# Expert weights fetched in pieces of two ring slots, in a 256-token mixture-of-experts and latent-attention kernel

## The chip, the cores and the metric

One core of one Trainium2 chip. The metric is the device time of one execution in microseconds, lower is better.

## The reference

Float32 throughout. A first block on 256 tokens of width 1024: differential and dilated attention, then an expert-choice feed-forward layer with 16 experts, in which every expert picks 32 tokens:

```
xe = h[ie]                                   # 32 rows picked for this expert
he = silu(xe @ w_gate) * (xe @ w_up)         # 1024 -> 2816, for each of 16 experts
y[ie] += (he @ w_down) * ge                  # 2816 -> 1024
```

Then two layers on the tokens and a second stream of 256 context tokens: latent attention (MLA), an MLP of width 4096 with squared ReLU, neighbourhood attention, and another MLP. The context stream needs its own latent attention, its first MLP, and the keys and values for the neighbourhood attention. All weights are read once from HBM: 792.78 MB, of which the experts are the greater part.

## The kernel before

All large weights go through one ring of 8 slots in SBUF (`SLOTS, SLOT = 8, 3072`: 12 KB per partition and slot). `plan` puts a piece at the next place of a list; place n lies in slot n % 8. SP's queue issues the list strictly in order (`feed`, and `Loop.feed` for the looped experts): before it issues place n it waits until the user of place n − 8 has released the slot, and then starts one DMA that fills it and counts up the slot's semaphore. TensorE waits on that semaphore (`arrived`) before it uses the piece, and counts up another (`released`, `Loop.uses`) after the last matmul that reads it.

An expert has 24 pieces: 16 of gate and up in turn (128 rows of 2816 columns, one row of 11,264 B per partition), then 8 of down (three rows of 1024 per partition, 12,288 B in one run; the eighth has one). `expert_pe` walks through them; I call the work on one of them a step: step i uses piece i, for steps 0 to 15 with 8 matmuls at line 2251 and 8 at line 2256 (each matmul is two in the trace, float32 in two passes, and not every one is recorded apart), for steps 16 to 23 at line 2283. Around them stand the turning of the hidden rows (2263, 2271), the gathering of the next expert's 32 rows as xe (2292) and the scattering of the result (2304). The gains of norm2_g are multiplied in by VectorE when it copies xe out of PSUM (`gathered`).

Experts 0 to 5 and 14, 15 are written out; experts 6 to 13 run in a loop over four pairs (`Loop`). After certain steps the kernel does work for the context stream (`between`): in experts 0 to 5 its latent attention (`CTX_AFTER`), in the looped ones its MLP, in 14 and 15 keys and values (`KEYS_AFTER`, `VALUES_AFTER`). The weights for it are singles in the same ring. In the looped experts `MLP_AFTER = {2: (1, 0), 6: (2, 0), 9: (1, 1), 13: (2, 1)}` says after which step each of the four MLP pieces is planned, and after the same step it is used:

```
pair_srcs.append(lambda m, d=d, i=i: moe_piece(m * 2 + (LEAD + d), i))
if i in MLP_AFTER:
    w, g = MLP_AFTER[i]
    pair_srcs.append(lambda m, w=w, g=2 * d + g: mlp_piece(0, w, m * 4 + g))
```

A first-layer piece (w1) has 1 KB rows and is multiplied at line 2444, a second-layer piece (w2) has 4 KB rows and is multiplied at line 2452. Before expert 0 its first four pieces are loaded into a buffer of their own (`ahead`, `EARLY = 4`), during the first block's attention.

At the start ACT's queue loads bias and norm rows into `vrow`, in two batches; a matmul turns them into the columns `vcol`. VectorE waits for the lambda rows (line 1357) and then copies the first projections out of PSUM; TensorE waits for the second batch (`later_loaded`, line 1275) before the last of them.

Of the kernel before, what the change touches and what calls it, by code (L numbers as in the profile page):

```python
# [16 lines left out]
ALU = mybir.AluOpType  # L17
# [34 lines left out]
V_ADA, V_N1, V_N2, V_C, V_SUB, V_QN, V_KVN, V_BQKV, V_LN, V_NF, V_ALL = 0, 96, 104, 112, 128, 129, 133, 135, 159, 223, 231  # L52
# [68 lines left out]
def build(nc, A):  # L121
    ctx = ExitStack()
    with nc.Block(no_gpsimd_drain=True) as block, ctx:
# [9 lines left out]
        vcol = sb("vcol", [232])  # L133
# [48 lines left out]

        class Loop:
# [3 lines left out]
            def __init__(self, srcs, turns):  # L187
                assert len(srcs) % SLOTS == 0
                self.srcs, self.turns, self.n0, self.used = srcs, turns, len(pieces), {}
                for i in range(len(srcs) * turns):  # L190
                    if i < SLOTS:
                        plan(*srcs[i](0))
                    else:
                        loads[len(pieces) % SLOTS] += 1
                        arrival[len(pieces)] = 16 * loads[len(pieces) % SLOTS]
                        pieces.append(None)

            def arrived(self, pe, m, i):
                pe.wait_ge(slot_loaded[(self.n0 + i) % SLOTS], m * (16 * len(self.srcs) // SLOTS) + arrival[self.n0 + i])
                return self.n0 + i  # L200

            def uses(self, i, s, value, per_turn):

                self.used[i] = (s, value, per_turn)

# [7 lines left out]
            def feed(self, sp):  # L213
# [3 lines left out]
                def load(m, i, after, turn):  # L217
                    s, value, per = self.used[after]
                    src, cols = self.srcs[i](m)
                    dst = slot(self.n0 + i, cols)  # L220
                    if len(src.shape) == 3:
                        dst = dst.rearrange("p (k f) -> p k f", k=src.shape[1])
                    sp.wait_ge(s, turn * per + value)
                    sp.dma_start(dst, src).then_inc(slot_loaded[(self.n0 + i) % SLOTS], 16)
# [12 lines left out]
        def feed(sp, limit=None):  # L237

            while fed[0] < len(pieces) and (limit is None or fed[0] < limit):
                n = fed[0]  # L240
                if pieces[n] is None or (n >= SLOTS and n - SLOTS not in released):
                    return
                if n >= SLOTS:
                    sp.wait_ge(*released[n - SLOTS])
                src, cols = pieces[n]
                dst = slot(n, cols)
# [3 lines left out]
                fed[0] += 1  # L250
# [1003 lines left out]
        def _(pe):  # L1254
# [16 lines left out]
            def beside(k):  # L1271
                if k == 1:
                    for n in (8, 9, 10, 11):
                        run_p.out_of(pe, n)
                    pe.wait_ge(later_loaded, 16 * 9)
                    run_v2.pe(pe)
# [21 lines left out]
        def _(act):  # L1298
# [26 lines left out]
            load_rows(rows[5:], later_loaded)  # L1325
            for i, name in enumerate(("lam_q1", "lam_k1", "lam_q2", "lam_k2")):
# [124 lines left out]
        PIECES = 24  # L1451

        def moe_piece(e, i):

            if i < 2 * KC:
                src = (gate_d, up_d)[i % 2]
                return src[bass.ds(e * D + (i // 2) * P, P), :], D_FF
            c = 3 * (i - 2 * KC)
            n = min(3, FCH - c)
            rows = down_d[bass.ds(e * D_FF, D_FF), :].rearrange("(p c) f -> p c f", p=P)  # L1460
            return rows[:, c:c + n, :], n * D

# [23 lines left out]
        def mlp_piece(layer, w, g):  # L1486

            if w == 1:
# [9 lines left out]
        CTX_AFTER = {(0, 8): ("dq",), (0, 12): ("dkv",), (1, 3): ("uq",), (1, 10): ("ukv",),  # L1498
                     (4, 2): ("o0",), (4, 6): ("o1",), (4, 10): ("o2",)}
        MLP_AFTER = {2: (1, 0), 6: (2, 0), 9: (1, 1), 13: (2, 1)}  # L1500
        ids_c, moe_ids = {}, {}
        EARLY = 4

        def plan_expert(e):
            for i in range(PIECES):
                if e == 0 and i < EARLY:
                    continue
                moe_ids[e, i] = plan(*moe_piece(e, i))
                plan_mla(ids_c, *CTX_AFTER.get((e, i), ()))
                for after, which in ((KEYS_AFTER, 1), (VALUES_AFTER, 2)):  # L1510
                    if (e, i) in after:
                        name = after[e, i]
                        r = int(name[2])
                        ids_c[name] = plan(A["na_w_qkv_2"][0, 2 * r * P:2 * (r + 1) * P, D * which:D * (which + 1)]
                                           .rearrange("(k p) f -> p k f", p=P), 2 * D)
# [4 lines left out]
        for d in range(2):  # L1520
            for i in range(PIECES):
                pair_at[d, i] = len(pair_srcs)
                pair_srcs.append(lambda m, d=d, i=i: moe_piece(m * 2 + (LEAD + d), i))
                if i in MLP_AFTER:
                    w, g = MLP_AFTER[i]
                    pair_at[d, "mlp", i] = len(pair_srcs)
                    pair_srcs.append(lambda m, w=w, g=2 * d + g: mlp_piece(0, w, m * 4 + g))
# [54 lines left out]
        ahead = sb("first_expert", [EARLY, D_FF], mid)  # L1582
# [53 lines left out]
        def gather_mms(chosen, lo):  # L1636

            return [((P, lo + c * CAP, lo + c * CAP + CAP), h[:, t, c * P:(c + 1) * P], chosen(t), t == 0, t == NT - 1, False, None)
                    for c in range(KC) for t in range(NT)]

        def gathered(bank):
            gain = vcol[:, V_N2:V_N2 + KC].rearrange("p (c o) -> p c o", o=1).to_broadcast([P, KC, CAP])
            return nc.vector.tensor_tensor(xe[:, :, :], bank[:, 0:KC * CAP].rearrange("p (c s) -> p c s", c=KC), gain, ALU.mult)

        def first_gathered(bank):
            gain = vcol[:, V_N2:V_N2 + KC].rearrange("p (q b o) -> p q b o", b=2, o=1).to_broadcast([P, 4, 2, CAP])
            return nc.vector.tensor_tensor(xe[:, :, :].rearrange("p (q b) s -> p q b s", b=2),
                                           bank[:, 0:KC * CAP].rearrange("p (b q s) -> p q b s", b=2, q=4), gain, ALU.mult)
# [5 lines left out]
        run_g = Run([Job([((P, b * P, b * P + P), picked[:, b * P:b * P + P], ident, True, True, True, None) for b in range(2)],  # L1654
# [584 lines left out]
        GATE, REST, UP = 0, 1, 2  # L2239

        def expert_pe(pe, e, piece, used, between):
# [3 lines left out]
            for i in range(2 * KC):  # L2245
                k, up = divmod(i, 2)
                if i < 2:
                    pe.wait_ge(e_add, e * 2 + (i + 1))
# [4 lines left out]
                for j in range(4):  # L2253

                    two = w[:, :, 16 + 2 * min(j, 2):18 + 2 * min(j, 2)]
                    last = nc.tensor.matmul(ps[32 * j:32 * j + 32, REST, 256 * up:256 * up + 256], xe[:, k, :], two,  # L2256
# [9 lines left out]
            for i in range(2 * KC, PIECES):  # L2266
                w = piece(i)
                if i == 2 * KC + 3:
                    pe.wait_ge(e_h, e * 2 + 2)
                    for n in range(2):  # L2270
                        last = nc.tensor.transpose(ps[:, REST, P * n:P * n + P], hg[:, 512 + n:768:2], ident)  # L2271
# [36 lines left out]
        def expert_act(act, e, beside=None):  # L2308
            act.wait_ge(moe_used, e * PIECES + 2 * KC)
            nc.scalar.activation(eg[:, 0:512], ps[:, 0, :], ACT.Tanh, scale=0.5).then_inc(e_exp, 1)  # L2310
            nc.scalar.activation(eg[:, 512:768], ps[:, REST, 0:256], ACT.Tanh, scale=0.5).then_inc(e_exp, 1)
# [7 lines left out]
        def expert_dve(dve, e, beside=None):  # L2319
            for n, (lo, hi, gate, up) in enumerate(((0, 512, ps[:, GATE, :], ps[:, UP, :]),  # L2320
                                                    (512, 768, ps[:, REST, 0:256], ps[:, REST, 256:512]))):
# [6 lines left out]
            nc.vector.tensor_scalar(hgT[:, 512:768], ps[:, REST, 0:256], 0.5, None, ALU.mult).then_inc(e_trV, 1)  # L2328
# [13 lines left out]
        def _(pe):  # L2342
# [67 lines left out]
            def straight(e):  # L2410
                def piece(i):
                    if (e, i) not in moe_ids:
                        pe.wait_ge(ahead_loaded[i], 16)
                        return ahead[:, i, :]
                    arrived(pe, moe_ids[e, i])
# [882 lines left out]
```

## Time and profile before

| | us |
|---|---|
| median of 3 runs | 2396.52 (2392.99 to 2400.0) |
| the profiled execution, its own time | 2396.87 |
| its span, first to last instruction | 2394.8 |
| TensorE (PE) busy | 2148.3 |
| VectorE (DVE) busy | 730.2 |
| ScalarE (ACT) busy | 230.2 |

The time is that of the device; the span leaves out what lies before the first and after the last instruction. PE is the matmul part of TensorE and PEld its weight loads; SPq and ACTq are the queues from which DMAs are issued. A row of a timeline gives start, duration, engine, line, operation, what it writes and reads, how many instructions are merged in it, and in brackets how long the engine was idle before and what it waited for.

### The profile page before, as it was taken

To read this page: it belongs to the slowest core of one execution; us is meant where nothing else is said; L and a number is where in the kernel's file an instruction comes from. 1 tells how busy PE (TensorE), PEld (TensorE's weight loads), DVE (VectorE), ACT (ScalarE), POOL (GpSimd) and SP (SyncE) were. 2 spreads that over 40 slices of the span, in tenths; PEclk is the share of its full clock that TensorE was granted. 3 is DMA by queue.
4 is the path that set the end of the run, shared out by engine and by line. 5 is a ranking of instruction groups with operands and counts; after the bars stand their busy time and mean duration, and the time that the engine had idled before them with its cause. 6 is when DMAs were issued, how large, how long until landed. Compare 5 with 4: busy or idle time off the path is not lost.

```text
span 2394.8 us, 30192 instructions
## 1 busy us (share of the span) xinstructions
PE 2148.3 (90%) x12970; PEld 1171.1 (49%) x12970; DVE 730.2 (30%) x1537; ACT 230.2 (10%) x539; POOL 52.3 (2%) x117
## 2 busy tenths in 40 slices
PE   8999998889878888889888886998999999989998
PEld 7544353343324334334333342534669946746953
DVE  1242111211300100100100103011347867575876
ACT  1231110000100000000000000001320000160000
POOL 0000000000000000000000000000000003000000
PEclk9999999999899999999999999998999999999999
DMA  8899999999999999999999999999509456334550
GB/s 322 324 421 383 400 408 424 424 424 422 425 424 413 420 419 412 420 420 410 421 420 409 421 418 423 421 415 370 207 18 285 169 211 227 125 93 138 174 193 35
DMA packets 160387, 796.88 MB, mean 333 GB/s; under 512 B 15523, under 2 KB 79754, under 8 KB 107202
## 3 DMA queue, kind: packets, MB, share of 16 engines
q1 hardware_dynamic: 150792, 783.43, 81.5%
q10 hardware_dynamic: 9466, 11.53, 1.5%
q8 instruction: 106, 1.74, 0.3%
q14 instruction: 23, 0.19, 0.0%
HBM read 792.78 MB, written 7.19 MB: 334 GB/s over the span
## 4 chain that ended last, share of the span: by engine, by line
PE 63%; DMA 29%; DVE 5%; issue 1%; ACT 1%; SPq 0%; ACTq 0%; DVEq 0%
DMA ring<-in_mlp_w 12%; PE ps L293 10%; PE ps L2797 8%; DMA ring<-in_w_down 8%; PE ps L326 7%; PE ps L2808 7%; PE ps L2283 5%; PE ps L2452 5%; PE ps L2251 5%; DMA ring<-in_w_gate 3%; PE ps L2256 3%; DMA ring<-in_w_up 3%; PE ps L2304 2%; PE ps L2814 2%; PE ps L421 1%
## 5 line engine op out<-in xcount | busy, mean ns | idle before, releaser
L2251 PE MATMUL ps<-ring,xe 128*32 128x512 f32 x2016 | 286.2, 635 | 71.4 <-DMA ring<-in_w_up 32.2
L2283 PE MATMUL ps<-ring,expert_work 128*32 128x512 f32 x1408 | 255.5, 692 | 34.8 <-DMA ring<-in_w_down 23.6
L2256 PE MATMUL ps<-ring,xe 128*32 128x256 f32 x2016 | 197.3, 460 | 0.0
L2283 PEld LDWEIGHTS ps<-ring,expert_work 128*32 128x32 f32 x1408 | 62.9, 121 | 188.7 <-issue 122.9
L2256 PEld LDWEIGHTS ps<-ring,xe 128*32 128x32 f32 x2016 | 70.1, 110 | 164.3 <-issue 164.3
L2251 PEld LDWEIGHTS ps<-ring,xe 128*32 128x32 f32 x2016 | 56.0, 112 | 182.6 <-issue 55.6
L2444 PE MATMUL ps<-hT,ring 128*128 128x256 f32 x512 | 114.8, 383 | 15.1 <-DMA ring<-in_mlp_w 15.1
L2452 PE MATMUL ps<-ring,c_qT 128*128 128x512 f32 x256 | 114.1, 599 | 12.8 <-DMA ring<-in_mlp_w 12.8
L2444 PEld LDWEIGHTS ps<-hT,ring 128*128 128x128 f32 x512 | 96.1, 190 | 37.3 <-DMA ring<-in_mlp_w 23.4
L2564 DVE TENSOR_TENSOR c_qT<-c_qT 128x512 f32<-128x512 f32 x16 | 11.1, 693 | 336.7 <-ACT c_qT L2514 336.7
L2324 DVE SCALAR_TENSOR_TENSOR expert_work<-expert_work,ps 128x512 f32<-128x512 f32 (+1 forms) x32 | 17.6, 549 | 237.2 <-ACT expert_work L2310 237.2
L326 PE MATMUL ps<-hT,ring 128*128 128x256 f32 x384 | 85.9, 386 | 1.8 <-DMA ring<-in_na_w_qkv 1.1
L2452 PEld LDWEIGHTS ps<-ring,c_qT 128*128 128x128 f32 x256 | 47.4, 190 | 76.2 <-issue 76.2
L326 PEld LDWEIGHTS ps<-hT,ring 128*128 128x128 f32 x384 | 74.0, 194 | 15.1 <-issue 4.0
L2304 PE MATMUL ps<-expert_work,gs 128*128 128x512 f32 x128 | 61.2, 623 | 17.8 <-DVE expert_work L2335 17.8
L2328 DVE TENSOR_SCALAR expert_work<-ps 128x256 f32<-128x256 f32 x16 | 6.8, 425 | 217.4 <-PE ps L2271 217.4
L2292 PEld LDWEIGHTS ps<-chosen,h 128*128 128x128 f32 x512 | 60.7, 198 | 13.7 <-issue 13.6
L2292 PE MATMUL ps<-chosen,h 128*128 128x32 f32 x512 | 62.3, 282 | 0.0
L2797 PE MATMUL ps<-mlp_x_tokens,ring 128*128 128x128 f32 x512 | 59.8, 275 | 0.0
L2797 PE MATMUL ps<-mlp_n_tokens,ring 128*128 128x128 f32 x512 | 59.8, 275 | 0.0
L2797 PEld LDWEIGHTS ps<-mlp_x_tokens,ring 128*128 128x128 f32 x512 | 58.5, 192 | 0.0
L2797 PEld LDWEIGHTS ps<-mlp_n_tokens,ring 128*128 128x128 f32 x512 | 58.5, 192 | 0.0
(569 smaller groups left out, 2639.6 us busy)
## 6 DMA issues: line engine op xcount, KB each, us to landing
ring<-in_w_gate SPq DMA_DIRECT2D x126, 1408.0 KB, 19.4
ring<-in_w_up SPq DMA_DIRECT2D x126, 1408.0 KB, 20.1
ring<-in_w_down SPq DMA_DIRECT2D x112, 1536.0 KB, 23.4
ring<-in_mlp_w SPq DMA_DIRECT2D x96, 1024.0 KB, 8.0
ring<-in_ada_w SPq DMA_DIRECT2D x32, 1536.0 KB, 10.3
ring<-in_na_w_qkv SPq DMA_DIRECT2D x20, 1024.0 KB, 13.4
ring<-in_w_in SPq DMA_DIRECT2D x8, 1536.0 KB, 18.5
ring<-in_w_down SPq DMA_DIRECT2D x16, 512.0 KB, 23.4
```

The lines of the kernel that those rows point to most:

```text
L293: last = nc.tensor.matmul(bank[0:rows, lo:hi], lhsT, rhs, start=start, stop=stop)
L326: last = nc.tensor.matmul(self.part(i), lhsT, rhs, start=(k == 0 and i % self.per == 0), stop=(k == depth - 1), skip_group_check=True)
L2251: nc.tensor.matmul(ps[32 * j:32 * j + 32, UP if up else GATE, :], xe[:, k, :], w[:, :, 4 * j:4 * j + 4], start=(k == 0), stop=(k == KC - 1))
L2256: last = nc.tensor.matmul(ps[32 * j:32 * j + 32, REST, 256 * up:256 * up + 256], xe[:, k, :], two, start=(k == 0 and not up), stop=(k == K ...
L2283: last = nc.tensor.matmul(ps[32 * j:32 * j + 32, GATE if half else UP, :], hgT[:, at:at + 32], w[:, (c - c0) * D + 512 * half:(c - c0) * D ...
L2292: nc.tensor.matmul(ps[:, 3, lo:hi], lhsT, rhs, start=start, stop=stop)
L2304: last = nc.tensor.matmul(ps[:, 2 * t + half, :], gs[:, t * P:(t + 1) * P], ye[:, 512 * half:512 * half + 512], start=True, stop=True)
L2444: last = nc.tensor.matmul(ps[:, 3, S * fc:S * fc + S], w1[:, k, fc * P:(fc + 1) * P], buf["hT"][:, k, :], start=(k == 0), stop=(k == KC - 1))
L2452: last = nc.tensor.matmul(ps[:, CB[2 * t + half], :], m_h1[:, g, S * fc + t * P:S * fc + (t + 1) * P], w2[:, fc, 512 * half:512 * half + 512],
L2797: last = nc.tensor.matmul(ps[:, bank + b, at * P:at * P + P], lhs[:, k, :], rhs[:, k, :], start=(k == 0), stop=(k == 3), skip_group_check= ...
L2808: return nc.tensor.matmul(ps[:, BANK[n], :], lhs, rhs, start=(g == 0), stop=(g == FAST - 1), skip_group_check=True)
L2814: last = nc.tensor.matmul(ps[:, LATE_BANK[t, half], :], h1(g)[:, fc, t * P:(t + 1) * P], w2[:, fc, 512 * half:512 * half + 512], start=(g ...
```

## The change

An expert's pieces become 12 wide ones (u0 to u11) of two ring slots each: u0, u2, u4, u6 are gate, u1, u3, u5, u7 up, with two neighbouring rows of the matrix per partition (22,528 B in one run); u8 to u11 are down with six rows per partition (24,576 B in one run), the last with four. One DMA fills both slots, one semaphore tells that it has landed, and both slots are released after the second half's step: u3, for instance, is used in steps 6 and 7, u6 in steps 12 and 13. A wide piece begins at an even slot; where the list is at an odd place, a place is left out (`GAP`). The matmuls of a step keep number and shape; their order is now gate, gate, up, up. Since a partition holds rows 2p and 2p + 1, the rows of xe are taken in that order: the gather reads every second column of h, and the gains come from a second copy of norm2_g in that order (`V_N2R`), loaded by two more DMAs on ACT's queue that read every second element.

The context's singles are planned in new places, mostly two at a time, and used after nearly the same steps as before. In a looped expert the ring's order is

```
u0 u1 w1 w2 u2 u3 u4 w1' w2' u5 u6 u7 u8 u9 u10 u11
```

(w1, w2 for group 0, w1', w2' for group 1). w1 is used after step 3, w2 after step 7, w1' after step 9, w2' after step 13.

```diff
+        def both_slots(n, cols):
+            s = n % SLOTS
+            return ring[:, s:s + 2, :].rearrange("p a b -> p (a b)")[:, 0:cols]
...
                 def load(m, i, after, turn):
-                    s, value, per = self.used[after]
+                    if self.srcs[i] == REST:
+                        return
+                    two = i + 1 < n and self.srcs[i + 1] == REST
                     src, cols = self.srcs[i](m)
-                    dst = slot(self.n0 + i, cols)
+                    dst = both_slots(self.n0 + i, cols) if two else slot(self.n0 + i, cols)
...
+                    s, value, per = self.used[after + 1 if two else after]
                     sp.wait_ge(s, turn * per + value)
                     sp.dma_start(dst, src).then_inc(slot_loaded[(self.n0 + i) % SLOTS], 16)
...
+            for r in range(2):
+                act.dma_start(vrow[V_N2R % P + 4 * r:V_N2R % P + 4 * r + 4, V_N2R // P, :],
+                              A["norm2_g"].rearrange("l (j p r) -> r (l j) p", p=P, r=2)[r],
+                              allow_slow_non_contiguous=True).then_inc(later_loaded, 16)
...
+        def moe_piece(e, u):
+
+            if u < KC:
+                src = (gate_d, up_d)[u % 2]
+                return src[bass.ds(e * D + (u // 2) * 2 * P, 2 * P), :].rearrange("(p r) f -> p (r f)", r=2), 2 * D_FF
+            c = 6 * (u - KC)
+            n = min(6, FCH - c)
             rows = down_d[bass.ds(e * D_FF, D_FF), :].rearrange("(p c) f -> p c f", p=P)
             return rows[:, c:c + n, :], n * D
...
-        CTX_AFTER = {(0, 8): ("dq",), (0, 12): ("dkv",), (1, 3): ("uq",), (1, 10): ("ukv",),
-                     (4, 2): ("o0",), (4, 6): ("o1",), (4, 10): ("o2",)}
-        MLP_AFTER = {2: (1, 0), 6: (2, 0), 9: (1, 1), 13: (2, 1)}
+        CTX_LOADED = {(0, 4): ("dq",), (0, 6): ("dkv",), (1, 1): ("uq",), (1, 5): ("ukv",), (4, 1): ("o0", "o1"), (4, 5): ("o2",)}
+        NA_LOADED = {(14, 5): (1, 0), (14, 8): (1, 2), (15, 1): (2, 0), (15, 4): (2, 2)}
+        MLP_LOADED = {1: 0, 4: 1}
+        MLP_AFTER = {3: (1, 0), 7: (2, 0), 9: (1, 1), 13: (2, 1)}
...
-        EARLY = 4
+        EARLY = 2
...
+            for u in range(WIDE):
+                pair_at[d, u] = len(pair_srcs)
+                pair_srcs += [lambda m, d=d, u=u: moe_piece(m * 2 + (LEAD + d), u), REST]
+                if u in MLP_LOADED:
+                    g = MLP_LOADED[u]
+                    for w in (1, 2):
+                        pair_at[d, "mlp", w, g] = len(pair_srcs)
+                        pair_srcs.append(lambda m, w=w, g=2 * d + g: mlp_piece(0, w, m * 4 + g))
...
-            return [((P, lo + c * CAP, lo + c * CAP + CAP), h[:, t, c * P:(c + 1) * P], chosen(t), t == 0, t == NT - 1, False, None)
-                    for c in range(KC) for t in range(NT)]
+            return [((P, lo + c * CAP, lo + c * CAP + CAP), h[:, t, 2 * P * (c // 2) + c % 2:2 * P * (c // 2) + 2 * P:2], chosen(t),
+                     t == 0, t == NT - 1, False, None) for c in range(KC) for t in range(NT)]
...
-                k, up = divmod(i, 2)
+                k, up = 2 * (i // 4) + i % 2, (i % 4) // 2
...
                     def piece(i):
-                        return slot(pairs.arrived(pe, m, pair_at[d, i]), SLOT)
+                        return moe_step(both_slots(pairs.arrived(pe, m, pair_at[d, i // 2]), 2 * SLOT), i)
 
                     def used(i):
-                        pairs.uses(pair_at[d, i], moe_used, (LEAD + d) * PIECES + i + 1, 2 * PIECES)
+                        if i % 2:
+                            pairs.uses(pair_at[d, i // 2], moe_used, (LEAD + d) * PIECES + i + 1, 2 * PIECES)
```

In `expert_pe` the wait before the first up step moves from step 1 to step 2, and the context parts of experts 0 to 5, 14 and 15 stay after the steps after which they stood.

## Rows read from the trace of the kernel before

**Rows 1.** Page: busy TensorE, and GB/s in 40 slices of 60 us.
```profile
PE 2148.3 (90%) x12970; PEld 1171.1 (49%) x12970; DVE 730.2 (30%) x1537; ACT 230.2 (10%) x539; POOL 52.3 (2%) x117
...
GB/s 322 324 421 383 400 408 424 424 424 422 425 424 413 420 419 412 420 420 410 421 420 409 421 418 423 421 415 370 207 18 285 169 211 227 125 93 138 174 193 35
```
**Rows 2.** Windows: us, busy per engine (count), granted clock, DMA share, GB/s.
```profile
220.00:260.00 40.00, 40.00 (x240) 18.68 (x236) 3.17 (x6) 3.11 (x6) 0.00 (x0) 1.00 0.91 364
...
717.60:810.00 92.40, 78.56 (x489) 35.43 (x490) 7.74 (x12) 3.26 (x6) 1.29 (x5) 0.98 1.01 417
...
1655.00:2394.00 739.00, 712.62 (x4024) 492.45 (x4024) 479.66 (x996) 99.20 (x234) 31.33 (x32) 0.99 0.47 160
```
**Rows 3.** DMA view, 652 to 680 us (expert 5): packets, MB, share of 16 engines.
```profile
DMA packets 1184, 11.89 MB, mean 425 GB/s; under 512 B 129, under 2 KB 129, under 8 KB 129
...
q1 hardware_dynamic: 1183, 11.87, 100.6%
```
**Rows 4.** DMA view, 2195 to 2225 us (first layer of the last MLP).
```profile
DMA packets 5389, 5.46 MB, mean 182 GB/s; under 512 B 96, under 2 KB 5386, under 8 KB 5386
...
q1 hardware_dynamic: 5386, 5.42, 57.3%
```
**Rows 5.** Timeline of TensorE, end of expert 5.
```profile
679.24 1.12 PE L2251 MATMUL ps<-ring,xe 128*32 128x512 f32 x8 [1.67 <-DMA ring<-in_w_up]
...
682.63 1.11 PE L2251 MATMUL ps<-ring,xe 128*32 128x512 f32 x8 [1.68 <-DMA ring<-in_w_gate]
...
709.71 1.92 PE L2283 MATMUL ps<-ring,expert_work 128*32 128x512 f32 x12 [1.78 <-DMA ring<-in_w_down]
...
713.41 3.16 PE L2283 MATMUL ps<-ring,expert_work 128*32 128x512 f32 x16 [1.78 <-DMA ring<-in_w_down]
717.46 3.67 PE L2304 MATMUL ps<-expert_work,gs 128*128 128x512 f32 x8 [0.89 <-DVE expert_work L2335]
```
**Rows 6.** Timeline of TensorE in the looped expert 8.
```profile
910.48 1.94 PE L2251 MATMUL ps<-ring,xe 128*32 128x512 f32 x8 [3.02 <-issue]
...
924.68 1.15 PE L2251 MATMUL ps<-ring,xe 128*32 128x512 f32 x8
...
926.20 1.13 PE L2251 MATMUL ps<-ring,xe 128*32 128x512 f32 x8
...
943.37 7.17 PE L2444 MATMUL ps<-hT,ring 128*128 128x256 f32 x32 [0.71 <-DMA ring<-in_mlp_w]
...
959.57 7.13 PE L2452 MATMUL ps<-ring,c_qT 128*128 128x512 f32 x16 [0.92 <-DMA ring<-in_mlp_w]
...
996.19 3.67 PE L2304 MATMUL ps<-expert_work,gs 128*128 128x512 f32 x8 [0.87 <-DVE expert_work L2335]
```
**Rows 7.** Windows, same columns as rows 2: the first steps of expert 8.
```profile
909.60:916.20 6.60, 5.72 (x36) 1.80 (x40) 0.00 (x0) 0.00 (x0) 0.00 (x0) 0.50 1.04 414
```
**Rows 8.** Timeline of TensorE: context parts in experts 4 and 14.
```profile
572.64 10.57 PE L326 MATMUL ps<-ring,c_qT 128*128 128x512 f32 x24
...
1535.09 7.17 PE L326 MATMUL ps<-hT,ring 128*128 128x256 f32 x32
```
**Rows 9.** DMA issues: count, KB each, median us from issue to landing.
```profile
ring<-in_w_gate SPq DMA_DIRECT2D x126, 1408.0 KB, 19.4
...
ring<-in_na_w_o SPq DMA_DIRECT2D x4, 1024.0 KB, 4.7
...
out<-x SPq DMA_DIRECT2D x1, 512.0 KB, 2.7
```
**Rows 10.** Timeline of VectorE and of ScalarE at the start.
```profile
41.90 0.29 DVE L1359 TENSOR_TENSOR probsT<-probsT 128x128 f32<-128x128 f32 x1 [26.95 <-DMA probsT<-in_lam_k]
...
66.31 0.66 ACT L487 ACTIVATE qkT<-ps 128x256 f32<-128x256 f32 x2 [23.56 <-PE ps L326]
```
**Rows 11.** Line 1559, the stores of the gates, element by element.
```profile
DMA to landing us min/median/max: 13.4/22.9/54.9
```
**Rows 12.** Lines 2263 and 2292, weight loads: ns min/median/max.
```profile
L2263 PEld LDWEIGHTS ps<-cst,expert_work x64: 196/212/231, 263.0 to 1622.8; 128*128 128x128 f32 x64
...
L2292 PEld LDWEIGHTS ps<-chosen,h x512: 186/192/334, 269.7 to 1634.4; 128*128 128x128 f32 x171
```

More of the change, by code:

```diff
@@ L181, in plan, with plan_wide, wide @@
             return n
+        REST, GAP = "second slot of a wide piece", "slot left out"
+        def plan_wide(src, cols):
+            if len(pieces) % 2:
+                pieces.append(GAP)
+            n = plan(src, cols)
+            pieces.append(REST)
+            return n
+        def wide(n):
+            return n + 1 < len(pieces) and pieces[n + 1] == REST
+        def both_slots(n, cols):
+            s = n % SLOTS
+            return ring[:, s:s + 2, :].rearrange("p a b -> p (a b)")[:, 0:cols]
         class Loop:
@@ L204, in uses @@
                 self.used[i] = (s, value, per_turn)
+                if i + 1 < len(self.srcs) and self.srcs[i + 1] == REST:
+                    self.used[i + 1] = (s, value, per_turn)
             def end(self):
@@ L240, in feed @@
                 n = fed[0]
-                if pieces[n] is None or (n >= SLOTS and n - SLOTS not in released):
+                two = wide(n)
+                if pieces[n] is None or (n >= SLOTS and n - SLOTS not in released) \
+                        or (two and n >= SLOTS and n - SLOTS + 1 not in released):
                     return
+                if pieces[n] == GAP:
+                    released[n] = released[n - SLOTS]
+                    fed[0] += 1
+                    continue
                 if n >= SLOTS:
                     sp.wait_ge(*released[n - SLOTS])
+                    if two and released[n - SLOTS + 1] != released[n - SLOTS]:
+                        sp.wait_ge(*released[n - SLOTS + 1])
                 src, cols = pieces[n]
-                dst = slot(n, cols)
+                dst = both_slots(n, cols) if two else slot(n, cols)
                 if len(src.shape) == 3:
@@ L249, in feed @@
                 sp.dma_start(dst, src).then_inc(slot_loaded[n % SLOTS], 16)
-                fed[0] += 1
+                fed[0] += 2 if two else 1
         def arrived(pe, n):
@@ L2255, in expert_pe @@
                     two = w[:, :, 16 + 2 * min(j, 2):18 + 2 * min(j, 2)]
-                    last = nc.tensor.matmul(ps[32 * j:32 * j + 32, REST, 256 * up:256 * up + 256], xe[:, k, :], two,
+                    last = nc.tensor.matmul(ps[32 * j:32 * j + 32, SIDE, 256 * up:256 * up + 256], xe[:, k, :], two,
                                             start=(k == 0 and not up), stop=(k == KC - 1), skip_group_check=True)
@@ L2411, in piece @@
                 def piece(i):
[L2412 to L2415, printed above, removed]
-                    return slot(moe_ids[e, i], SLOT)
+                    u = i // 2
+                    if (e, u) not in moe_ids:
+                        pe.wait_ge(ahead_loaded[u], 16)
+                        return moe_step(ahead[:, u, :], i)
+                    arrived(pe, moe_ids[e, u])
+                    return moe_step(both_slots(moe_ids[e, u], 2 * SLOT), i)
                 def used(i):
-                    if (e, i) in moe_ids:
-                        released[moe_ids[e, i]] = (moe_used, e * PIECES + i + 1)
+                    if (e, i // 2) in moe_ids and i % 2:
+                        n = moe_ids[e, i // 2]
+                        released[n] = released[n + 1] = (moe_used, e * PIECES + i + 1)
                 expert_pe(pe, e, piece, used, lambda i: context(e, i))
@@ L2456, in mlp_part @@
                         last.then_inc(c_used, 1)
-                        pairs.uses(pair_at[d, "mlp", i], c_used, 4 * d + 2 * g + w, 8)
+                        pairs.uses(pair_at[d, "mlp", w, g], c_used, 4 * d + 2 * g + w, 8)
                     expert_pe(pe, m * 2 + (LEAD + d), piece, used, mlp_part)
```

103 lines of the change are left out of this document (54 added, 49 removed).

## The prediction

> **What bounds the kernel now.** I read the page first, then the windows by stretch, the DMA view of single stretches, and the timelines of TensorE and of SP's queue. The page shows TensorE busy 90% and DMA at 400 to 425 GB/s in most of the first 27 of 40 slices [rows 1]. The windows tell which of the two sets the time: in the experts' stretches the 16 DMA engines are busy for 1.01 of the time (packets overlap a little, so the share passes 1) while TensorE has 78.6 of 92.4 us [rows 2]. So from about 80 us to the last expert at 1655 us a microsecond in which DMA moves nothing is a microsecond of the span; the reader should look for such moments. After 1655 us the share is 0.47, DMA no longer decides, and the change touches nothing there. In expert 5 TensorE simply follows the landings: gate and up pieces 3.39 us apart (679.24 to 682.63), down pieces 3.70 (709.71 to 713.41) [rows 5]. Three looped experts take 996.19 − 717.46 = 278.7 us, 92.9 each [rows 5, 6], against 16 x 3.39 + 7 x 3.70 + 1.2 = 81.3 for an expert's own pieces, so the four context pieces cost 11.6 us.
>
> **What longer rows save.** Per expert and engine, gate and up go from 16 x 8 to 8 x 8 row packets, down from 8 x 8 to 4 x 8: 96 fewer. In 652 to 680 us 1054 row packets of 11 to 12 KB and 129 tiny ones take 1.006 x 28 x 16 = 451 us of engine time, 0.427 us each [rows 3]; in a stretch of 1 KB packets, 5290 take 0.573 x 30 x 16 = 275 us, 0.052 each [rows 4]. A line through both leaves 0.014 us per packet whatever its size; that a down piece costs 3.70/3.39 = 1.09 of a gate piece, exactly its bytes, leaves nothing. I take 0.010: 1.0 us per expert (bounds 0 and 1.4), 16 us in 16 experts. A wide gate or up piece then occupies DMA for 6.7 us, a wide down piece 7.3, the last one (four chunks) 4.9.
>
> Here a rule speaks for the change: the Trainium skill (DMA: Bandwidth & Descriptors, "Anatomy of one DMA" and "Rules for kernel authors") says to merge transfers, as each pays about 2.0 us besides its bytes. The change removes 12 issues per expert, 192 in all, so by that rule as an estimate up to 384 us would go. The trace disagrees: pieces land 3.39 us apart at 424 GB/s, with no such gap, because several are in flight.
>
> **What the new order costs.** SP issues pieces strictly in order, each after the slot eight places earlier is free. Before, a context piece stands directly behind the expert piece after which it is used, so slots come free in the order in which SP asks for them. Now singles come in twos, to keep wide pieces on even slots. In a looped expert the ring's order is u0, u1, w1, w2, u2, u3, u4, w1', w2', u5, u6, u7, u8 and so on, but TensorE uses w2 only after u3 and w2' only after u6. Two places starve DMA.
>
> First, w2' needs w2's slot. When u3 has landed, TensorE still has two steps and w2's products before that slot is free. A step takes 1.52 us (924.68 to 926.20), w2's products 7.13 (959.57) [rows 6]. From release to landing of a lone transfer there are 2.7 us for 512 KB and 4.7 for 1024 KB, of which at 424 GB/s 1.2 and 2.5 are data [rows 9]: 1.5 to 2.2 us beside the data; I take 2.0. So DMA must live 3.0 + 7.1 + 2.0 = 12.1 us on what is already issued: u4 (6.7) and w1' (64 packets per engine of 0.052: 3.3), together 10.0. It stands idle 2.1 us. In SP's queue u5, u6 and u7 wait behind w2', though the slots of u5 are free.
>
> Second, u8 needs both slots of w1' and w2'. When u6 has landed, the same 12.1 us pass, and only u7 (6.7) is under way: idle 5.4 us. Late next is the down part: u8 lands some 9 us after w2' is done, and TensorE waits for it.
>
> I followed one expert from landing to landing: TensorE has caught up before u3 and before u6 (after w1, 7.17 us [rows 6], it waits for u2), so both waits start at the landing; nothing later wins the time back, since DMA is full in between. Sum per looped expert: −1.0 + 2.1 + 5.4 = +6.5 us.
>
> The clock can add to it. Steps now come in pairs with some 3.7 us of nothing between them. After 3.02 us without a matmul the granted clock is 0.50, the 1.2 GHz level [rows 6, 7], and the same eight matmuls take 1.94 us instead of 1.15: a step of about 2.6 and two steps 2.1 us longer [rows 6]. If both places start at the lower level, an expert loses 4.2 us more: +10.7. A shorter gap leaves the clock up, so I take halfway: 8.6 us, 69 us in eight experts (bounds 8 x 6.5 = 52 and 8 x 10.7 = 86).
>
> The other eight experts save 8 us and lose some of the same kind. Expert 4: o0 and o1 stand together behind u1, o1 is used after step 6, and u5 needs its slot: 1.5 + 10.6 [rows 8] + 2.0 − 6.7 (u4) = 7.4. Expert 14: nk3 is used after step 20, and the next expert's u0 needs its slot: 1.9 + 7.2 [rows 8] + 2.0 − 4.9 = 6.2; nk1 gives 0.8 or less; expert 15 about 0 to 2. Experts 0 and 1 run context parts of 9 to 14 us in the middle of a wide piece, whose two slots are then held; DMA already dips there to 0.91 [rows 2]. That costs between nothing and one wide piece at two places, 0 to 13 us; I take 6. Together +21 − 8 = +13 (bounds +6 and +29, the saving 0 in the upper one).
>
> **Edits that cost about nothing.** Strided columns for the gather's weights: TensorE's loads for line 2263 read every fourth column and take 212 ns, those of line 2292 read neighbours, 192 [rows 12]; 32 loads per expert at 0 to 20 ns are 0.6 us at most, in the down part where TensorE waits for pieces. The four-dimensional gain on VectorE and the other order of gate and up change no count of instructions. Half of SP's issues: SP mostly waits for slots, so nothing. Two loads of norm2_g with single elements on ACT's queue ahead of the lambda rows: VectorE waits for those until 41.90, and ScalarE needs its next bank only at 66.31 [rows 10]. Elements of 4 bytes are slow beside full queues (the gate stores, 1024 elements each, land after 13.4 to 54.9 us [rows 11]); the new ones are 512 each, but from four partitions, perhaps on few engines. A landing up to 23 us later is hidden; beyond that VectorE, ScalarE's evacuations and then the ada pieces are late. Bounds 0 and 10 us; I take 0, because the queues empty after 44 us.
>
> **The sum.** 2396.9 (the profiled execution; the median of the runs, 2396.5, is 0.4 lower) + 69 + 13 = 2479 us.
>
> **The rivals.** *Faster*: DMA never starves, and only the shorter packet list counts: 2397 − 16 = 2381. For it speaks that a piece now lands 19.4 us after its issue [rows 9], so there is a queue; against it that this queue is made of slots asked for in the order of their release, while the new order leaves one wide piece or one and a single. It decides from the point where more than 12.1 us of transfers are already issued when u3, and when u6, has landed. The merging rule of the Trainium skill (DMA: Bandwidth & Descriptors, "Rules for kernel authors") points this way too. *No change*: idle of 1 us per looped expert balances the saving: 2397. *Rows cut as before*: the long rows go out in the old packets; the stalls stay and the saving goes: 2479 + 16 = 2495. *TensorE becomes the bound*: the lower clock holds through most steps; 78.6 us of work plus 16 x 1.0 for steps and some 10 for the down part plus 8 us of waits is about 113 us per looped expert, 20 more than now: 2397 + 160 + 13 = 2570. Against it: the context products, 7 us each four times per expert, bring the clock back.
>
> **Chances.** Starved DMA as summed 0.70, faster 0.12, no change 0.04, rows cut 0.06, TensorE the bound 0.08. The likeliest case alone goes from 2396.9 + 52 + 6 − 14 (8 for 0.5 us less latency at the 16 places, 6 for 0.4 us more saving in 16 experts) = 2441 to 2396.9 + 86 + 29 + 8 (no saving in the looped experts) = 2520; with the cut rows it holds nearly 0.75, so I reach to 2432 and 2525 and leave the faster case and the longest one out. Slower by over 0.3% (7 us, about what a measurement of this kernel tells from no change) 0.84, within 0.04, faster 0.12.
>
> **What the profile after would show.** In looped experts: DMA's share under 1, about 0.92; two gaps per expert, after w1' and after u7; SP's issue of w2' right behind the last product of w2, and that of u8 behind w2'; the time from issue to landing of w2' and u8 far under 20 us; periods near 101 us instead of 92.9. In stretches with full queues packets per megabyte halve and GB/s rises by about 1%. The granted clock falls more often. Wrong would be: a share of 1.01 throughout; gaps elsewhere, above all before 220 us; or TensorE waiting for nothing while DMA idles, in which case its work and not the order of slots is the bound.

## The result, and the profile after

The median after is 2530.41 us (2522.67 to 2534.12, 6 runs) against 2396.60 for the kernel before on the same chip: 1.0556 times [1.0545, 1.0568], 134 us slower. Sign and places were forecast, the size was not: 82 us were forecast, and the time lies 5 us above the range. The profiled execution took 2529.17 us.

The page after: span, busy time and count of the engines, granted clock and GB/s in 40 slices, groups of instructions, and DMA issues (count, KB each, median us to landing).

```profile
span 2527.1 us, 29815 instructions
...
PE 2175.9 (86%) x12970; PEld 1182.5 (47%) x12970; DVE 729.7 (29%) x1537; ACT 230.3 (9%) x539; POOL 52.4 (2%) x117
...
PEclk9999989999988989889899898999999999999999
...
GB/s 298 367 422 327 427 346 428 430 425 360 431 424 329 389 367 386 378 331 376 367 388 361 328 395 359 426 326 422 288 131 143 229 197 185 225 76 125 167 184 49
...
L2308 PE MATMUL ps<-ring,xe 128*32 128x512 f32 x2016 | 314.0, 693 | 168.3 <-DMA ring<-in_w_up 107.4
...
L2349 PEld LDWEIGHTS ps<-chosen,h 128*128 128x128 f32 x512 | 62.4, 198 | 13.0 <-issue 13.0
...
ring<-in_w_gate SPq DMA_DIRECT2D x63, 2816.0 KB, 20.0
...
ring<-in_mlp_w SPq DMA_DIRECT2D x96, 1024.0 KB, 5.7
...
ring<-in_w_down SPq DMA_DIRECT2D x48, 3072.0 KB, 18.4
```

TensorE's work has hardly grown (2175.9 us against 2148.3 [rows 1]) while the span grew by 132. The GB/s line shows the place: before it stood above 400 in nearly every slice up to the last expert [rows 1]; now slices near 430 stand among others of 328 to 395. To split the loss by stretch I took the start of the scatter (line 2361, was 2304) of experts 5, 13 and 15. TensorE's timeline after, those three with parts of experts 7 and 8 between them:

```profile
735.81 3.67 PE L2361 MATMUL ps<-expert_work,gs 128*128 128x512 f32 x8 [0.89 <-DVE expert_work L2392]
...
899.99 1.94 PE L2308 MATMUL ps<-ring,xe 128*32 128x512 f32 x8 [3.48 <-DMA ring<-in_w_gate]
...
975.74 1.16 PE L2308 MATMUL ps<-ring,xe 128*32 128x512 f32 x8 [3.33 <-DMA ring<-in_w_up]
...
978.92 7.13 PE L2512 MATMUL ps<-ring,c_qT 128*128 128x512 f32 x16
...
1006.08 1.16 PE L2308 MATMUL ps<-ring,xe 128*32 128x512 f32 x8 [3.48 <-DMA ring<-in_w_gate]
...
1009.30 7.13 PE L2512 MATMUL ps<-ring,c_qT 128*128 128x512 f32 x16
...
1026.88 6.06 PE L2340 MATMUL ps<-ring,expert_work 128*32 128x512 f32 x24 [4.30 <-DMA ring<-in_w_down]
...
1581.86 3.67 PE L2361 MATMUL ps<-expert_work,gs 128*128 128x512 f32 x8 [0.91 <-DVE expert_work L2392]
...
1779.52 3.67 PE L2361 MATMUL ps<-expert_work,gs 128*128 128x512 f32 x8 [0.94 <-DVE expert_work L2392]
```

The same scatter before, of experts 13 and 15 (that of expert 5 is in [rows 5]):

```profile
1462.99 3.67 PE L2304 MATMUL ps<-expert_work,gs 128*128 128x512 f32 x8 [0.88 <-DVE expert_work L2335]
...
1647.66 3.67 PE L2304 MATMUL ps<-expert_work,gs 128*128 128x512 f32 x8 [0.89 <-DVE expert_work L2335]
```

| stretch, us | before | after | more | forecast |
|---|---|---|---|---|
| start to the end of expert 5 | 717.46 [rows 5] | 735.81 | +18.4 | with experts 14, 15: +13 |
| eight looped experts | 745.5 | 846.1 | +100.5 | +69 |
| experts 14, 15 | 184.7 | 197.7 | +13.0 | see above |
| the rest | 747.14 | 747.58 | +0.4 | 0 |

The windows after (columns as in [rows 2]): the looped experts, experts 14 and 15, a stretch with full queues, and the two places of expert 7.

```profile
735.80:1576.00 840.20, 652.86 (x3879) 295.40 (x3882) 61.20 (x95) 25.48 (x47) 10.36 (x40) 0.91 0.88 367
1576.00:1779.50 203.50, 168.98 (x1040) 77.21 (x1033) 35.84 (x56) 12.03 (x22) 1.29 (x5) 0.94 0.94 393
640.00:700.00 60.00, 48.43 (x354) 19.83 (x352) 18.16 (x27) 5.92 (x10) 0.77 (x3) 0.93 1.01 431
877.20:882.20 5.00, 5.00 (x32) 1.72 (x34) 0.00 (x0) 0.00 (x0) 0.00 (x0) 1.00 0.28 53
904.80:914.00 9.20, 9.20 (x43) 3.70 (x39) 0.00 (x0) 0.00 (x0) 0.00 (x0) 0.96 0.17 43
```

The loss is idle DMA: in the looped experts the share is 0.88 where it was 1.01 [rows 2], and the rate 367 GB/s. In the last two windows TensorE is busy all the time while DMA has almost nothing to do; that is not a shortage of bandwidth but of issued transfers. SP's queue in expert 8 shows why (time, duration; the first row is the issue of w2', that of w1' was at 968.10):

```profile
986.23 0.38 SPq L255 DMA_DIRECT2D ring<-in_mlp_w  x1
986.80 0.34 SPq L255 DMA_DIRECT2D ring<-in_w_up  x1
987.39 0.35 SPq L255 DMA_DIRECT2D ring<-in_w_gate  x1
989.31 0.33 SPq L255 DMA_DIRECT2D ring<-in_w_up  x1
1016.62 3.58 SPq L255 DMA_DIRECT2D ring<-in_w_down  x4
```

The products of w2 end at 978.92 + 7.13 = 986.05, w2' goes out at 986.23 and u5, u6 and u7 right behind it. The products of w2' end at 1016.43, and u8 goes out at 1016.62.

### The profile page after: what moved, and what is told of

Read it like the earlier page. It is cut to its first block, busy times and chain, and to the rows that moved or that the text cites. A ratio compares the mean times of both kernels' runs of the same rounds, so it can differ in the third digit from the quotient of the medians.

```text
span 2527.1 us, 29815 instructions
## 1 busy us (share of the span) xinstructions
PE 2175.9 (86%) x12970; PEld 1182.5 (47%) x12970; DVE 729.7 (29%) x1537; ACT 230.3 (9%) x539; POOL 52.4 (2%) x117
## 2 busy tenths in 40 slices
DMA packets 133769, 796.86 MB, mean 315 GB/s; under 512 B 13483, under 2 KB 77714, under 8 KB 103114
## 4 chain that ended last, share of the span: by engine, by line
PE 59%; DMA 32%; DVE 4%; SPq 2%; issue 1%; ACT 1%; ACTq 0%; DVEq 0%
DMA ring<-in_w_up 11%; DMA ring<-in_w_down 10%; PE ps L332 10%; DMA ring<-in_w_gate 9%; PE ps L2857 8%; PE ps L2868 6%; PE ps L365 6%; PE ps L2308 5%; PE ps L2512 5%; PE ps L2340 4%; PE ps L2313 3%; SPq L255 2%; PE ps L2874 2%; PE ps L460 1%; PE ps L2361 1%
## 5 line engine op out<-in xcount | busy, mean ns | idle before, releaser
L2308 PE MATMUL ps<-ring,xe 128*32 128x512 f32 x2016 | 314.0, 693 | 168.3 <-DMA ring<-in_w_up 107.4
L2340 PE MATMUL ps<-ring,expert_work 128*32 128x512 f32 x1408 | 242.7, 692 | 66.9 <-DMA ring<-in_w_down 63.5
L2313 PE MATMUL ps<-ring,xe 128*32 128x256 f32 x2016 | 207.2, 482 | 0.0
L2308 PEld LDWEIGHTS ps<-ring,xe 128*32 128x32 f32 x2016 | 60.8, 119 | 281.8 <-issue 114.1
L2313 PEld LDWEIGHTS ps<-ring,xe 128*32 128x32 f32 x2016 | 74.7, 118 | 187.1 <-issue 187.1
L2349 PEld LDWEIGHTS ps<-chosen,h 128*128 128x128 f32 x512 | 62.4, 198 | 13.0 <-issue 13.0
## 6 DMA issues: line engine op xcount, KB each, us to landing
ring<-in_w_down SPq DMA_DIRECT2D x48, 3072.0 KB, 18.4
```

The source lines that it names most:

```text
L2308: nc.tensor.matmul(ps[32 * j:32 * j + 32, UP if up else GATE, :], xe[:, k, :], w[:, :, 4 * j:4 * j + 4], start=(k == 0), stop=(k == KC - 1))
L2313: last = nc.tensor.matmul(ps[32 * j:32 * j + 32, SIDE, 256 * up:256 * up + 256], xe[:, k, :], two, start=(k == 0 and not up), stop=(k == K ...
L2340: last = nc.tensor.matmul(ps[32 * j:32 * j + 32, GATE if half else UP, :], hgT[:, at:at + 32], w[:, (c - c0) * D + 512 * half:(c - c0) * D ...
L2349: nc.tensor.matmul(ps[:, 3, lo:hi], lhsT, rhs, start=start, stop=stop)
```

## The experiments

The theory: SP issues strictly in order, the new list asks for slots in another order than they come free, and pieces of two slots leave little issued meanwhile. Rival A: long rows or wide pieces are slow in themselves. Rival B: TensorE, with two steps per landing and a lower clock, is the bound. In all tables the ratio is to the kernel before, run beside.

**The order of use alone.** Nothing but the steps after which the singles are used changes: the wide pieces and the ring's order stay. In the first kernel w2 and w2' follow right after the next piece's first step, in the second only w2 does.

```diff
-        MLP_AFTER = {3: (1, 0), 7: (2, 0), 9: (1, 1), 13: (2, 1)}
+        MLP_AFTER = {3: (1, 0), 4: (2, 0), 9: (1, 1), 10: (2, 1)}   # first kernel
+        MLP_AFTER = {3: (1, 0), 4: (2, 0), 9: (1, 1), 13: (2, 1)}   # second kernel
```

> The changed kernel, but in the looped experts the second-layer pieces w2 and w2' are used after steps 4 and 10 instead of 7 and 13; wide pieces and the ring's order stay. Starved slots (SP's in-order wait for w2's slot leaves DMA without work): both gaps of the looped experts close, which in the profile after are about 5.0 and 8.1 us, 8 x 13.1 = 105 us in all: 2530 - 105 = 2425 us. Rival (the wide transfers themselves, or a clock that falls between wide pieces, make the loop slower, wherever w2 is used): within 20 us of 2530.

> As the kernel with both pieces moved, but only w2 is used early (after step 4); w2' stays after step 13. Starved slots: only the gap before w2' closes, 8 x 5.0 = 40 us: 2490 us, and the gap before u8 stays at 7 to 9 us. Rival (wide transfers or the clock): 2520 to 2530 us.

| | us | ratio |
|---|---|---|
| both gaps | 2423.74 (2421.79 to 2426.66) | 1.0118 [1.0101, 1.0135] |
| the first only | 2476.86 (2474.68 to 2484.34) | 1.0350 [1.0329, 1.0371] |

Windows of the first kernel, looped experts:

```profile
750.00:1480.00 730.00, 622.66 (x3852) 285.25 (x3850) 64.39 (x100) 27.36 (x49) 10.37 (x40) 0.96 1.00 419
```

Windows of the second, its remaining gap:

```profile
791.50:799.80 8.30, 8.30 (x39) 3.28 (x41) 0.00 (x0) 0.00 (x0) 0.00 (x0) 1.00 0.25 82
```

The same wide pieces at 1.00 and 419 GB/s: rival A falls, and with it B, since TensorE has the same products. Each place went where it was addressed: 107 us for both, 54 for the first and 53 for the second by the medians (105, 49 and 56 by the ratios). The second gap is shorter in the second kernel than after the change (a mean of 7.0 us over the experts against 8.1, by the packets), so closing the first gave more than the 40 expected.

**The other experts.** The same idea for experts 0, 1, 4, 14 and 15, on top of the first kernel; and then two keys and one list place moved once more.

```diff
-        KEYS_AFTER = {(14, 11): "nk0", (14, 14): "nk1", (14, 17): "nk2", (14, 20): "nk3"}
+        KEYS_AFTER = {(14, 11): "nk0", (14, 12): "nk1", (14, 17): "nk2", (14, 18): "nk3"}  # third kernel
+        KEYS_AFTER = {(14, 11): "nk0", (14, 12): "nk1", (14, 15): "nk2", (14, 16): "nk3"}  # fourth
-        VALUES_AFTER = {(15, 2): "nv0", (15, 5): "nv1", (15, 8): "nv2", (15, 11): "nv3"}
+        VALUES_AFTER = {(15, 3): "nv0", (15, 4): "nv1", (15, 9): "nv2", (15, 10): "nv3"}
-        NA_LOADED = {(14, 5): (1, 0), (14, 8): (1, 2), (15, 1): (2, 0), (15, 4): (2, 2)}
+        NA_LOADED = {(14, 5): (1, 0), (14, 7): (1, 2), (15, 1): (2, 0), (15, 4): (2, 2)}   # fourth
...
-                elif at == (0, 8):
+                elif at == (0, 9):
                     lat.pe_down(pe, 0, NT)
-                elif at == (0, 12):
+                elif at == (0, 13):
...
-                elif at == (1, 10):
+                elif at == (1, 11):
...
-                elif at == (4, 6):
+                elif at == (4, 3):
...
-                elif at == (4, 10):
+                elif at == (4, 11):
```

> As the kernel with w2 and w2' moved, and in experts 0, 1, 4, 14 and 15 the context parts moved so that each single is used at the end of the wide piece before or in the first half of the next (o1 after step 3, nk1 after 12, nk3 after 18, nv1 after 4, nv3 after 10; dq, dkv, ukv after the second half of their wide piece). Starved slots: of the 45 us of gaps outside the looped experts some 30 go as well: 2425 - 30 = 2395 us, and as DMA needs some 15 us less for longer rows it could come out a little under the kernel before. Rival: 2500 us or more.

> As the kernel with all singles early, and in expert 14 nk2 and nk3 are planned after u7 instead of u8 and used after steps 15 and 16. Starved slots: the last gap of that kernel beyond those of the kernel before (6 us at 1542 to 1550 us) closes: 2399 - 6 = 2393 us, 4 us or 0.15% under the kernel before. Rival (what wide pieces save is lost elsewhere, so no order of the singles beats the kernel before): 2396 us or more.

| | us | ratio |
|---|---|---|
| third | 2399.34 (2396.93 to 2402.20) | 1.0018 [1.0008, 1.0027] |
| fourth | 2394.90 (2392.31 to 2403.22) | 0.9999 [0.9990, 1.0009] |

The other experts had cost 24 us of the 134, and the last two keys 4; the third kernel came out 4 us above the time expected. With all of it mended the wide pieces are as fast as the kernel before and no faster: the 0.15% under it that was expected of the fourth lies just outside the interval, and level, its rival, lies inside. TensorE's timeline of the fourth kernel, scatters of experts 6 and 13:

```profile
810.17 3.67 PE L2361 MATMUL ps<-expert_work,gs 128*128 128x512 f32 x8 [0.92 <-DVE expert_work L2392]
...
1459.17 3.67 PE L2361 MATMUL ps<-expert_work,gs 128*128 128x512 f32 x8 [0.92 <-DVE expert_work L2392]
```

That is 649.0 / 7 = 92.7 us an expert, 93.2 before: in the looped experts, where DMA now stands for 4 us in all, the wide pieces do pay, by half a microsecond.

**The order without the width.** The kernel before, narrow pieces, with w1 and w2 planned together and used after the same steps as in the changed kernel.

```diff
-        MLP_AFTER = {2: (1, 0), 6: (2, 0), 9: (1, 1), 13: (2, 1)}
+        MLP_LOADED = {3: 0, 9: 1}
+        MLP_AFTER = {3: (1, 0), 7: (2, 0), 9: (1, 1), 13: (2, 1)}
...
-                if i in MLP_AFTER:
-                    w, g = MLP_AFTER[i]
-                    pair_at[d, "mlp", i] = len(pair_srcs)
-                    pair_srcs.append(lambda m, w=w, g=2 * d + g: mlp_piece(0, w, m * 4 + g))
+                if i in MLP_LOADED:
+                    g = MLP_LOADED[i]
+                    for w in (1, 2):
+                        pair_at[d, "mlp", w, g] = len(pair_srcs)
+                        pair_srcs.append(lambda m, w=w, g=2 * d + g: mlp_piece(0, w, m * 4 + g))
...
```

> The kernel before with its narrow pieces; in the looped experts alone w1 and w2 are planned together, after pieces 3 and 9, and used after steps 3, 7, 9 and 13, as in the change. Starved slots: the same two gaps without any wide piece, one step shorter each, since a piece of one slot lands by itself: 1.5 + 7.1 + 4.1 - 10.1 = 2.6 us and 5.9 us per expert, 68 us: 2465 us, up to 2482 with the lower clock. Rival (wide transfers or the clock between wide pieces): 2397 us.

It took 2434.11 us (2430.78 to 2435.51), 1.0156 [1.0140, 1.0173]: 38 us, not 68. Windows of the two places in one expert:

```profile
754.00:759.80 5.80, 5.80 (x33) 2.12 (x35) 0.00 (x0) 0.00 (x0) 0.00 (x0) 1.00 0.37 107
786.20:788.50 2.30, 2.30 (x23) 0.76 (x26) 0.00 (x0) 0.00 (x0) 0.00 (x0) 1.00 0.46 102
```

The expectation was wrong at the second place. Behind w2' the next piece after u7's two halves is the first down piece, and narrow it needs the slot of w1' alone; it goes out early and gives DMA 3.7 us more. The gaps, 3.0 and 1.5 us on average, make 4.5 x 8 = 36 us, nearly all of the loss. So the order alone starves DMA, and the width makes it nearly three times as bad: looped experts lose 37 us by the order and 100 by both.

**The second place by its width.** The changed kernel with the down part of the looped experts in eight narrow pieces.

```diff
+                if u >= KC:
+                    for i in (2 * u, 2 * u + 1):
+                        pair_at[d, "down", i] = len(pair_srcs)
+                        pair_srcs.append(lambda m, d=d, i=i: down_piece(m * 2 + (LEAD + d), i))
+                    continue
                 pair_at[d, u] = len(pair_srcs)
...
```

> The changed kernel, but in the looped experts the down part comes again in eight narrow pieces; gate, up, w1, w2 and their places stay. Starved slots with coupled pairs (a wide u8 needs the slots of w1' and of w2', though w1' has long been used): the first narrow down piece needs w1's slot alone and goes out early, 3.7 us of work more for DMA, so the second gap shrinks from 8.1 to about 4.4 us: 8 x 3.7 = 30 us less, some 2 us lost for shorter rows: 2503 us. Rival (the second gap comes from TensorE's clock or from late landings of wide pieces alone): 2525 to 2535 us.

It took 2505.15 us (2494.80 to 2506.69), 1.0455 [1.0439, 1.0470], 25 us less than the changed kernel. Windows of the two places in one expert, and SP's issue of its first down piece:

```profile
870.00:874.80 4.80, 4.80 (x31) 1.83 (x33) 0.00 (x0) 0.00 (x0) 0.00 (x0) 1.00 0.19 44
900.80:906.80 6.00, 6.00 (x31) 2.30 (x33) 0.00 (x0) 0.00 (x0) 0.00 (x0) 1.00 0.17 33
...
883.25 0.33 SPq L255 DMA_DIRECT2D ring<-in_w_down  x1
```

The first gap stays, the second falls from 8.1 to about 4.5 us on average. The first down piece, for which the slot of w1' is enough (the expectation says w1), goes out long before the second place; the wide u8 waits for both slots of w1' and w2' because it has two.

**TensorE's time between landing and release.** The changed kernel with one of the two inner slices of w2's products left out in the looped experts, so that w2's result is only partly computed.

```diff
-                                    for fc in range(2):
+                                    for fc in range(1):
```

> The changed kernel with half of the second-layer products of the context MLP left out in the looped experts (one of the two inner slices), so the part after steps 7 and 13 takes 3.6 instead of 7.1 us; nothing else moves. Starved slots: TensorE's time from landing to release is on DMA's path, both gaps shrink by 3.55 us each: 8 x 7.1 = 57 us less, 2473 us. Rival (DMA stalls for a reason of its own, TensorE has slack): 2525 us or more.

It took 2476.35 us (2474.77 and 2477.92), 1.0332 [1.0314, 1.0350], 54 us less. Windows of the two places in one expert:

```profile
870.00:872.50 2.50, 2.50 (x23) 0.78 (x25) 0.00 (x0) 0.00 (x0) 0.00 (x0) 1.00 0.61 118
895.50:901.00 5.50, 5.50 (x28) 2.10 (x32) 0.00 (x0) 0.00 (x0) 0.00 (x0) 1.00 0.27 71
```

About 3.6 us of products less at 16 places are 57 us; 54 came back. At these places nearly every microsecond that TensorE takes before it releases the slot is a microsecond in which DMA stands.

**The long rows by themselves.** The fourth kernel with each wide piece fetched by two DMAs, one row (or three) per partition each: slots, semaphores and order are the same, the packets are those of before (161,131 against 133,769 in the whole execution), and there are 190 issues more.

```diff
+        def two_halves(sp, dst, src, loaded):
+            at = 3 if len(src.shape) == 3 else D_FF
+            for lo, hi in ((0, at), (at, src.shape[1])):
+                if len(src.shape) == 3:
+                    sp.dma_start(dst[:, lo:hi, :], src[:, lo:hi, :]).then_inc(loaded, 16)
+                else:
+                    sp.dma_start(dst[:, lo:hi], src[:, lo:hi]).then_inc(loaded, 16)
...
-                    sp.dma_start(dst, src).then_inc(slot_loaded[(self.n0 + i) % SLOTS], 16)
+                    if two:
+                        two_halves(sp, dst, src, slot_loaded[(self.n0 + i) % SLOTS])
...
```

> As the kernel with the keys early, but every wide piece comes in two DMAs of one half each (rows of 11 and 12 KB again, twice the packets and twice the issues for expert pieces), into the same two slots and on the same semaphore. The price of a packet from the rows of before, 0.010 us besides its bytes: 16 experts x 1.0 us = 16 us more than the kernel with the keys early, bounds 0 and 22: 2409 us. Rival by the rule of a fixed 2 us per transfer: up to 2 us x 192 = 384 us more.

It took 2404.97 us (2399.42 to 2408.49), 1.0034 [1.0024, 1.0044]: 10 us more than the fourth kernel by the medians, 8 by the ratios, and 5 to 12 with their intervals. DMA view of this kernel in a stretch with full queues:

```profile
DMA packets 2481, 25.48 MB, mean 425 GB/s; under 512 B 277, under 2 KB 277, under 8 KB 277
```

The same view of the changed kernel:

```profile
DMA packets 1321, 25.85 MB, mean 431 GB/s; under 512 B 144, under 2 KB 144, under 8 KB 144
```

This kernel fetches in the packets of before and holds slots in pairs, and it is 8 us slower than before (2404.97 − 2396.65). So the long rows, together with 190 issues less, give 8 to 10 us, and the rest of the change (the pairs of slots, the places of the singles and the smaller edits) takes about 8. No run separates the parts of this rest, nor the rows from the issues. That is how the fourth kernel comes out level. That nothing in this direction beats the kernel before isn't shown: the fourth still has gaps of 4.5 us and less in the experts around the loop, which I didn't try to close (the kernel before has two of them too, of 4.0 and 1.8 us).

## Why the prediction was right in sign and short in size

**Right: the bound and the places.** DMA idles after w1' and after u7, in every looped expert, w2' is issued 0.2 us behind the last product of w2 and u8 0.2 us behind that of w2', and the order of use alone brings 107 us back. The faster case needed 12.1 us of transfers already issued, and the packets show 8.0 us at the first place and 4.7 at the second.

**Right: the 12.1 us.** From the landing of u3 (975.74) to packets in strength again (988.0) are 12.3 us; from that of u6 (1006.08) to 1018.2, 12.1. Two steps, the products and about 2.0 us from release to packets were the right terms; the first packets come 1.1 to 1.2 us after the release. (Times of packets are read from the trace packet by packet.)

**Wrong: "DMA must live 12.1 us on what is already issued: u4 (6.7) and w1' (3.3), together 10.0", and at the second place u7 (6.7).** The step takes it that none of this has been moved when TensorE sees the landing. But TensorE sees a landing only with the last of the 16 counts on the slot's semaphore, and these come at different times, as the semaphore updates in the trace show: for u3 twelve at 973.72 to 974.18 and four at 975.28 to 975.70, for u6 fifteen at 1004.22 to 1004.53 and one at 1006.04. I read each count as that of one DMA engine. At all 16 places the last came 1.4 to 2.0 us behind the middle ones, and meanwhile the quicker engines had gone on: when u3's first matmul starts, the packets left of u4 are 4.8 us of work for 16 engines and not 6.7, and at the second place 4.7 are left of u7. Over the 16 places 4.2 to 5.0 us were left, 4.8 on average. So the cover was 1.9 us shorter, about 1.5 for the slowest engine's lag behind the mean of all and 0.4 from a last packet to its count.

DMA's idle time, counted as the share of the 16 engines that moves nothing, is then 4.2 and 7.0 us in expert 8 instead of 2.1 and 5.4, as a mean over the experts at the same clock 4.1 and 6.9. That is 3.5 us an expert, 28 of the 31.5 us by which the looped experts were missed; most of the rest is the smaller saving, below. I had taken 2.0 us from lone transfers [rows 9], and a lone transfer doesn't show how far the engines drift apart under full queues. The trace of the kernel before does: in its looped experts the last count of a landing comes 3.3 us behind the mean of the 16, so the term, though not its size, could have been read there. Why some engines lag stays open.

The end of w1' shows the same. The DMA view of the changed kernel, 983 to 988.5 us; its digits are the busy share of the 16 engines in 40 slices of 0.14 us:

```profile
DMA  5422222222100000000000000000000932008479
...
DMA packets 215, 0.36 MB, mean 66 GB/s; under 512 B 10, under 2 KB 165, under 8 KB 215
```

About four packets at a time, of 16, are still in flight for more than a microsecond after the others have run out, and four of the 16 counts of w1' come at 984.83 to 985.19, where the twelve others had come by 983.82.

**Right by luck: the clock.** Where the steps ran at 1.00, the gaps in the packets were 3.8 to 4.2 and 6.9 to 7.0 us; where they began at the lower level, eight matmuls took 1.94 us (the row at 899.99, after 3.48 us without work), and the gaps were 5.2 to 6.1 and 7.9 to 9.2. It was so at 11 of the 16 places, where I had taken half, and cost some 1.5 us at a place instead of 2.1. In the mean over the experts the gaps are 5.0 and 8.1, 13.1 together; less 4.1 and 6.9 at the higher level, the clock added 2.1 us per expert, the value taken, because the two misses cancel. And the length of the wait alone, by which I had chosen, doesn't decide it: at 1006.08, after the same 3.48 us, eight matmuls took 1.16 us.

**Short: the other experts.** +13 forecast, +31.4 measured. The gaps there, read from the packets, are 8.9 us in expert 4 (7.4 forecast), 13.6 in expert 14 (about 7) and some 15 more than before in experts 0 and 1, for which I had taken 6 between 0 and 13. The cover that was counted too long can be part of it, which I didn't follow place by place; for experts 0 and 1 the bound was a guess at two places, and there were four.

**Longer rows.** 16 us forecast, bounds 0 and 22; 8 to 10 measured, the issues included, which over 27,362 packets on 16 engines is 0.005 to 0.006 us each instead of 0.010. The rate in full stretches went from 425 [rows 3] to 431 GB/s. The Trainium skill (DMA: Bandwidth & Descriptors, "Rules for kernel authors") says to coalesce many small transfers into one large one, and the runs agree in sign, for pieces that were not small. The estimate of 384 us from the 2.0 us per DMA of the Trainium skill (DMA: Bandwidth & Descriptors, "Anatomy of one DMA") doesn't hold: 190 issues and twice the packets are worth 8 to 10 us here. The Trainium skill fits that figure there to DMAs issued from GpSimd; these are issued by SP.

**The rivals.** Rows cut as before: no, 1321 packets carry 25.85 MB where before 1184 carried 11.89 [rows 3]. TensorE as the bound: no, by the first kernel.

**Edits costed at nothing.** The strided loads of the gather are 62.4 us for 512 (the row of line 2349; 60.7 before), 0.1 us an expert. The new norm2_g loads held the lambda rows back, and not by landing late, as I had reckoned: their issue alone took ACT's queue 22.41 us, and the lambda loads stand behind them. ACT's queue and VectorE after, at the start:

```profile
17.64 22.41 ACTq L1366 DMA_DIRECT2D kTc<-in_norm_g  x2
40.08 3.38 ACTq L1339 DMA_DIRECT2D probsT<-in_lam_q  x1
...
61.38 0.29 DVE L1402 TENSOR_TENSOR probsT<-probsT 128x128 f32<-128x128 f32 x1 [46.24 <-DMA probsT<-in_lam_k]
...
65.66 0.42 DVE L535 TENSOR_SCALAR qkT<-ps 128x256 f32<-128x256 f32 x1 [2.84 <-PE ps L365]
```

VectorE has the lambda rows at 61.38 instead of 41.90 [rows 10], 19.5 us later and inside the 23 that were given as hidden; VectorE's next copy waits for TensorE, and expert 0 starts at 206.63 us (208.23 before).

## What to carry to other kernels

Where one queue fills a ring strictly in order, a place may only be asked for when its last user is done: lay the pieces in the order in which they are used up, and compare, at each place where the orders differ, the work from landing to release with the transfers already issued. Here bigger pieces made such a place worse (8.1 us of idle DMA against 4.5 with a narrow down part), because one late slot held back two slots' worth of data. Of the transfers already issued count only what is left when the reader sees the landing: it comes with the slowest engine, and the others have by then moved part of what follows. And count the time from the release to the first packets.

## What I had not expected of the hardware

Under full queues the DMA engines do not finish a piece together: the last count of a landing came 1.4 to 2.0 us behind the middle ones, and DMA ran dry about 2 us sooner than the bytes behind a landing told. Two loads of 512 single elements of 4 bytes took ACT's queue 22.4 us to issue and put off the lambda rows behind them by 19.5 us. And rows of twice the length, half as many in the experts, brought 1.4% in rate in a full stretch (425 to 431 GB/s) but, with half the issues, only 0.4% of the time.
